# An early weight chunk in the place of near keys and values, and the last down-projection chunk summed in two banks of its own

## What was changed

Chunk 15 gets no ring slot. It is loaded, ahead of chunk 18, into `early_chunk`, which lies on `kT0` and `v0` (near keys and values, written later), once the gMLP's layer norm has read its gains there (`vln_ready`). Chunks 16 to 18 and later head chunks move to other slots: 16 after 3, 17 after 4, 18 after 5, 20 after 6, 22 after 8, 24 after 10, 19 after 12, 21 after 7, 26 after 13, 27 after 14; 28 and 29 follow 16 and 17 as before. The last chunk of the down projection is summed in banks 2 and 3, 256 columns each; VectorE adds bank 6 to x3 ahead of it, and then adds each half of the last chunk.

```diff
+EARLY = 2 * block_of("k", 0) + 1
+HEAD_SLOTS = dict(zip((EARLY + 1, EARLY + 2, EARLY + 3, EARLY + 5, EARLY + 4, EARLY + 6), (3, 4, 5, 6, 0, 7)))
-OUT_SLOTS = [c % RING for c in range(OWN_CHUNKS[-1] - 3, OWN_CHUNKS[-1] + 1)]
-AFTER_HEAD = OUT_SLOTS + [c % RING for c in range(OWN_CHUNKS[-1] + 1, 2 * V_BLOCKS[0])] + \
+OUT_SLOTS = [8, 9, 10, 11]
+AFTER_HEAD = OUT_SLOTS + [1, 2, 3, 4] + \
...
-FULL[N_CHUNKS - 1] = ("down_done", 1)
+FULL[N_CHUNKS - 1] = ("down_done", 2)
...
+            with ExitStack() as early:
+                early_chunk = alloc(early, "early_chunk", [P, CHUNK])
             kT0 = alloc(head, "kT0", [P, PAIRS, N0])
             v0 = alloc(head, "v0", [P, 2, W])
...
-            for c in range(OWN_CHUNKS[-1] + 1, 2 * V_BLOCKS[0]):
-                chunk(c)
+            chunk(EARLY - 1)
+            chunk(EARLY + 1)
+            chunk(EARLY + 2)
+            sp.wait_ge(vln_ready, 2)
+            load(early_chunk[:], w_all[CHUNK_AT[EARLY]:CHUNK_AT[EARLY + 1]].rearrange("(p n) -> p n", n=CHUNK), early_loaded)
...
+                if c < N_CHUNKS - 1:
+                    for i in range(2):
+                        ins = both_halves(6, h1T[:, m, OWN * i:OWN * i + OWN], [w[:, i, 0:W], w[:, i, W:D]],
+                                          m == 0 and i == 0, m == NF // 2 - 2 and i == 1)
+                    ins.then_inc(chunk_done, 1)
+                    continue
                 for i in range(2):
-                    if c == N_CHUNKS - 1 and i == 1:
+                    if i == 1:
                         pe.wait_ge(last_row_loaded, 16)
-                    ins = both_halves(6, h1T[:, m, OWN * i:OWN * i + OWN], [w[:, i, 0:W], w[:, i, W:D]],
-                                      m == 0 and i == 0, m == NF // 2 - 1 and i == 1)
-                ins.then_inc(down_done if m == NF // 2 - 1 else chunk_done, 1)
+                    for n in range(2):
+                        ins = both_halves(2 + n, h1T[:, m, OWN * i:OWN * i + OWN],
+                                          [w[:, i, W * e + 256 * n:W * e + 256 * (n + 1)] for e in range(2)], i == 0, i == 1, 256)
+                        if i == 1:
+                            ins.then_inc(down_done, 1)
...
-            v.wait_ge(down_done, 1)
+            v.wait_ge(*used(N_CHUNKS - 2))
+            link(v.tensor_tensor(y_out, x3[:], ps[:, 6, :], ALU.add))
             for n in range(2):
                 half = slice(n * 256, (n + 1) * 256)
-                v.tensor_tensor(y_out[:, half], x3[:, half], ps[:, 6, half], ALU.add).then_inc(y_done, 1)
+                v.wait_ge(down_done, n + 1)
+                v.tensor_tensor(y_out[:, half], y_out[:, half], ps[:, 2 + n, 0:256], ALU.add).then_inc(y_done, 1)
```

More of the change, by code:

```diff
@@ L137 @@
 SLOTS = EXTRA_0 + EXTRA
-V_FIRST, V_LAST = ([(2 * b + e) % RING for b in V_BLOCKS] for e in range(2))
-OUT_SLOTS = [c % RING for c in range(OWN_CHUNKS[-1] - 3, OWN_CHUNKS[-1] + 1)]
-AFTER_HEAD = OUT_SLOTS + [c % RING for c in range(OWN_CHUNKS[-1] + 1, 2 * V_BLOCKS[0])] + \
+EARLY = 2 * block_of("k", 0) + 1
+HEAD_SLOTS = dict(zip((EARLY + 1, EARLY + 2, EARLY + 3, EARLY + 5, EARLY + 4, EARLY + 6), (3, 4, 5, 6, 0, 7)))
+V_FIRST, V_LAST = ([HEAD_SLOTS[2 * b + e] for b in V_BLOCKS] for e in range(2))
+OUT_SLOTS = [8, 9, 10, 11]
+AFTER_HEAD = OUT_SLOTS + [1, 2, 3, 4] + \
     [RING, RING + 1, RING + 2, EXTRA_0 + 1, EXTRA_0 + 2, EXTRA_0 + 3] + OUT_SLOTS[0:2] + \
@@ L149, in raw_slot @@
 def raw_slot(c):
+    if c in (EARLY, C_D0):
+        return None
     if c < C_OUT:
-        return c % RING
-    if c == C_D0:
-        return None
+        return HEAD_SLOTS.get(c, c % RING)
     n = c - C_OUT
@@ L159, in place @@
 def place(s):
-    return (11, 8, 0, 1, 3, 10, 5, 2, 7, 4, 9, 6)[s] if s < RING else s
+    return (4, 5, 0, 1, 2, 3, 10, 11, 8, 9, 6, 7)[s] if s < RING else s
 TAILED = (C_F0_GATE[2][2], C_F0_UP[2][1], C_F0_UP[2][2], C_F0_UP[2][3])
@@ L383, in build @@
             sem(n) for n in ("cdo_done", "x3_ready", "pair_done", "x3T_ready", "h1T_ready", "y_done"))
-        pair_used, first_parts_loaded, tails_loaded = sem("pair_used"), sem("first_parts_loaded"), sem("tails_loaded")
+        pair_used, first_parts_loaded, tails_loaded, early_loaded = (
+            sem(n) for n in ("pair_used", "first_parts_loaded", "tails_loaded", "early_loaded"))
         bank_full = {"pair_used": pair_used, "proj_done": proj_done, "gate_done": gate_done, "up_done": up_done, "cd_done": cd_done,
@@ L402, in raw @@
         def raw(c):
+            if c == EARLY:
+                return early_chunk
             return slots_all[:, place(raw_slot(c)), 0:chunk_size(c)]
@@ L427, in raw_ready @@
                 return tails_loaded, 16 * len(TAILED)
+            if c == EARLY:
+                return early_loaded, 16
             return loaded[raw_slot(c)], 16 * (slot_use(c) + 1)
```

## The computation

```python
def mixer_ab(h, w_in, ..., w_out):                 # layer 0
    proj = h @ w_in                                # 1024 x 5632: u, v (gMLP), then q, k, v of 3 groups
    ...                                            # gMLP gating, three dilated attentions
    return jnp.concatenate([a_out, b_out], axis=-1) @ w_out

def swiglu(h, w_gate, w_up, w_down):               # w_down: 2816 x 1024
    return (jax.nn.silu(h @ w_gate) * (h @ w_up)) @ w_down

for layer in range(2):
    x = x + (mixer_ab if layer == 0 else mixer_cd)(rms_norm(x, ...), ...)
    x = x + swiglu(rms_norm(x, ...), ...)
return x
```

## Baseline

| | |
|---|---|
| time, median of 3 runs | 380.8 us (379.18 to 441.26) |
| profiled execution, its own time | 379.81 us |
| its span, slowest core (6) | 378.0 us; the cores 374.8 to 378.0 us |
| TensorE matmul busy | 367.9 us, 97% |
| VectorE, ScalarE busy | 35%, 29% |
| main queue | 115.20 MB, 93.3% of 16 DMA engines' span |
| data rate by slices of 9.45 us | 31 GB/s in slice 9; 235 to 283 in slices 19 to 21; 316 to 369 in most others |
| TensorE's waits for weight loads in the last product, core 6 | 3.7 us, 4 times |
| the same, cores 0, 3, 4, 7 | 1.6, 0.7, 0.9, 3.2 us |

### One profiled run, no edit

How to read it: one execution, slowest core, us unless ns; L and a number is a source line. 1 busy time by engine, 2 the same in 40 slices (tenths; PEclk the granted TensorE clock), 3 DMA queues, 4 the chain that set the end, 5 groups by cost and what they waited for, 6 DMA issues and landing times.

```text
span 378.0 us, 9050 instructions; the slowest of 8 cores (374.8 to 378.0 us)
## 1 busy us (share of the span) xinstructions
PE 367.9 (97%) x3987; PEld 234.4 (62%) x3987; DVE 131.2 (35%) x312; ACT 109.0 (29%) x236; POOL 51.3 (14%) x83
## 2 busy tenths in 40 slices
PE   8999999999999999999999999999999999999965
PEld 8998799833787578887566654455555553334311
DVE  3768892280593653221211010200237842000000
ACT  3855812521563553222310200110318320011000
POOL 1010392035085000000000000000008400000000
PEclk9999999999999999999999999999999999999999
DMA  7999999909999999998999999999999999999991
GB/s 173 237 284 293 335 346 348 330 31 316 303 339 342 336 318 369 338 329 235 283 279 335 342 336 341 349 340 329 330 337 347 335 341 338 336 331 331 337 329 57
DMA packets 22918, 116.13 MB, mean 307 GB/s; under 512 B 3488, under 2 KB 4736, under 8 KB 12384
## 3 DMA queue, kind: packets, MB, share of 16 engines
q1 hardware_dynamic: 22592, 115.20, 93.3%
q10 hardware_dynamic: 288, 0.36, 0.3%
HBM read 115.29 MB, written 0.26 MB: 306 GB/s over the span
## 4 chain that ended last, share of the span: by engine, by line
PE 81%; DMA 12%; SPq 3%; DVE 2%; ACT 1%; issue 1%; DVEq 0%
PE ps L1305 33%; DMA slots<-w_all 12%; PE ps L1558 9%; PE ps L1253 6%; PE ps L1058 5%; PE ps L1060 5%; PE ps L1059 5%; PE ps L1069 4%; PE ps L1520 4%; PE ps L1271 3%; SPq L564 3%; PE ps L1283 1%; PE ps L1590 1%; PE ps L1216 1%; PE ps L1221 1%
## 5 line engine op out<-in xcount | busy, mean ns | idle before, releaser
L1305 PE MATMUL ps<-slots,xT_g 128*32 128x256 f32 x1152 | 63.8, 380 | 0.0
L1305 PEld LDWEIGHTS ps<-slots,xT_g 128*32 128x32 f32 x1152 | 36.7, 110 | 24.4 <-issue 1.0
L1058 PE MATMUL ps<-w_hi,xg 128*128 128x512 f32 (+1 forms) x108 | 43.9, 407 | 0.0
L1060 PE MATMUL ps<-w_lo,xg 128*128 128x512 f32 (+1 forms) x108 | 42.7, 395 | 0.0
L1059 PE MATMUL ps<-w_hi,xg 128*128 128x512 f32 (+1 forms) x108 | 42.6, 395 | 0.0
L1558 PE MATMUL ps<-slots,x3T 128*64 128x512 f32 (+1 forms) x192 | 38.8, 559 | 0.0
L1305 PE MATMUL ps<-slots,cat 128*32 128x512 f32 (+1 forms) x384 | 32.8, 488 | 0.0
L1305 PE MATMUL ps<-slots,hT 128*32 128x256 f32 x528 | 29.1, 379 | 0.0
L1060 PEld LDWEIGHTS ps<-w_lo,xg 128*128 128x128 f32 (+1 forms) x108 | 27.2, 252 | 2.4
L1059 PEld LDWEIGHTS ps<-w_hi,xg 128*128 128x128 f32 (+1 forms) x108 | 27.3, 253 | 2.1
L1058 PEld LDWEIGHTS ps<-w_hi,xg 128*128 128x128 f32 (+1 forms) x108 | 27.3, 252 | 2.1
(11 more groups left out here) (180 smaller groups left out, 411.8 us busy)
## 6 DMA issues: line engine op xcount, KB each, us to landing
slots<-w_all SPq DMA_DIRECT2D x82, 1024.0 KB, 16.8
slots<-w_all SPq DMA_DIRECT2D x13, 768.0 KB, 21.2
slots<-w_all SPq DMA_DIRECT2D x18, 512.0 KB, 16.0
slots<-w_all SPq DMA_DIRECT2D x12, 256.0 KB, 8.2
slots<-w_all SPq DMA_DIRECT2D x6, 384.0 KB, 7.2
xT<-xT_d SPq DMA_DIRECT2D x8, 256.0 KB, 7.2
v<-rows_d SPq DMA_DIRECT2D x1, 512.0 KB, 8.7
xres<-xres_d SPq DMA_DIRECT2D x4, 96.0 KB, 18.9
```

Of the source, the lines that this page charges most:

```text
L1058: pe.matmul(o, x_hi, hi, start=first, stop=False)
L1060: return pe.matmul(o, x_hi, lo, start=False, stop=last)
L1305: ins = pe.matmul(o, x[:, k, G * r:G * (r + 1)], columns_of(j), start=first, stop=last, skip_group_check=True)
```

## A guess before measuring

It took TensorE, hardly idle up to 360 us, and at the end the weight stream as the bounds. From 379.9 us it took 0.6 us for the stream and 0.4 us for the end: 378.9 us, range 377.0 to 380.5 us.

## Measured

Change in run time: -0.3%.

The kernel after the change took 379.31 us as the median of 22 runs (377.99 to 399.42), the kernel before 389.84 us (379.18 to 441.26). Eleven executions before and six after were disturbed (near 400 us, one 441 us) and are left out of every ratio and mean that follows. The ratio after to before is 0.997, with a 95% interval of 0.9958 to 0.9983. That is 0.3% or 1.1 us faster (0.6 to 1.6 us), and far within 2%. The profiled execution after took 380.0 us, its span on the slowest core (7) is 378.2 us, and the cores lie between 373.4 and 378.2 us.

What follows compares the result with a forecast made beforehand.

Steps and rivals of the forecast that it cites:

- The hole and the lead: From 76 to 84 us the weight stream idles; one more chunk under way before it puts later loads 3.1 us ahead.
- The place where the lead is lost: Near 175 us slots come free by TensorE's attention progress and almost nothing is queued, so a stream ahead dries up.
- What survives of it: Near 175 us only 0.5 us of queue can be cut, a bit more on other cores; counted as 0.6 us gained.
- The end is led by the stream: At the kernel's end the weight stream leads: products start after an idle 1.15 us that a load ended.
- The end's term: At the last down chunk, one of two half additions, 0.38 us, leaves the path; TensorE's total stays; counted as 0.4 us.
- The whole lead arriving: Rival at the end of the stream: all 3.1 us kept, plus 0.4 us, giving 376.4 us; no chance of its own.
- the way to no gain: Stream dries up completely near 175 us; two extra semaphores and small products eat the half addition: 380.0 us; no own chance.

Runs made afterwards that it cites:

- one-wait end: The kernel before with the last chunk in two banks, but VectorE waits for both halves of the last products before its first half addition; ratio 1.0002 to the kernel before.

## Looking back

### Why the prediction was partly right and where it was wrong

**The size of the change held, by luck.** I forecast 378.9 us, 1.0 us below the kernel before, as 0.6 us from the weight stream and 0.4 us from the end. Measured was 0.3%, 1.1 us (0.6 to 1.6 us). But the split between the two terms was wrong: the stream's part alone brought nothing, and the end's part alone 1.6 us (0.6 to 2.5 us). One term was too large and the other, by the timed runs, too small, so the sum is no proof of the reasons.

**The main cause of the outcome.** The large part of the change, the early weight chunk, fills a hole in the stream of loads and brings nothing: with it alone the kernel took 0.9993 of the time before (0.9968 to 1.0018). The small part, the new end (last chunk in two banks, last addition in two steps), carries the gain: with it alone the kernel took 0.9959 (0.9933 to 0.9984), and with the first half addition held back until the second half's products are done, 1.0002 (0.9986 to 1.0018).

**The hole and the lead: right, the size somewhat high.** I expected one more 1 MB chunk to be under way before the hole at 76 to 84 us, a lead of 3.1 us at 340 GB/s. After the change the eight cores did on average 2.2 us more of transfer there, and 0.4 us more from 84 to 90 us.

**The place where the lead is lost: right.** I expected it to run dry near 175 us, because a load issued then landed in 3.6 us with next to nothing ahead of it. From 170 to 190 us the eight cores transferred 2.6 us less than before (1.9 and 0.7 us), which is as much as they had gained.

**What survives of it: wrong.** This is the step that failed: "only 0.5 us of queue can be cut; other cores have a bit more; I count 0.6 us". It took the queue that can be cut at the first narrow place for time saved at the end, and did not ask whether the stream runs dry again behind it. The queue was cut by about that much: the mean over the eight cores of the shortest landing near 175 us fell from 4.3 to 3.7 us. Yet the term should have been about 0. With the early chunk alone, the ratio's interval reaches from 1.2 us faster to 0.7 us slower, and the mean of the eight cores' spans lay 0.2 us above the kernel before (0.1 us below to 0.5 us above).

There are further narrow places. With the load of a 1 MB chunk left out near 100 us, another lead of 3.1 us, the DMA share of the eight cores fell by 2.5 us of transfer between 110 and 130 us, and the ratio was 0.995. With one left out behind 190 us it fell by 2.0 us from 240 to 246 us, where SyncE waits for slots that the first SwiGLU's last gate and up products release in pairs; TensorE still waited up to 3.0 us for loads at the end, and the ratio was 0.9951. This place was visible before the change, as a share of 0.67 in 244 to 246 us on one core. With one left out behind 250 us no core waited for a load at the end, the ratio was 0.994 (0.992 to 0.996), and the mean of the cores' spans lay 2.5 us below that of the kernel before (373.9 against 376.4 us), where the one behind 190 us and the one near 100 us had brought 1.8 and 1.4 us and the new end without any lead 1.2 us. What isn't shown is where the early chunk's own remainder is lost: with it alone the share from 240 to 246 us was no lower than before (0.97 against 0.91), and the loss at 170 to 190 us already covers all that was gained.

**The end is led by the stream: right, for loads behind 250 us.** The run with a load left out there shows it, and its limit: of a lead of 3.1 us about 1.3 us arrive (2.5 less the 1.2 us of the new end, which was timed on another chip), then TensorE's own pace rules; on the slowest core its last 10 chunks are computed in one unbroken run of 17.40 us.

**The end's term: the mechanism right, the size open.** I counted one half addition, 0.38 us. From the first weight load for the last 512 KB row to the end of the additions the traces show 1.88 to 1.91 us before and 1.55 to 1.60 us with the new end, so 0.3 us. The timed gain of the end alone is 1.6 us (0.6 to 2.5 us). With the first half addition held back the ratio's gain was gone, but the mean of the cores was still 0.5 us below its kernel before, of 1.2 us with the new end alone. What the rest is isn't shown: the kernel before timed against itself gave 1.0004 (0.9979 to 1.0029), which shows no offset between builds but leaves room for 1 us. Falls of TensorE's clock near the end, which were rarer with the new end (10 of 56 executions against 33 of 58), may be part of it; this was not tested.

**The rivals.** The whole lead arriving (376.4 us) was wrong, and I had put it aside for the right reason. Of the way to no gain (380.0 us), the first half came true, the stream's lead brought nothing; the second did not, as two more semaphores and smaller products did not eat the half addition.

### What to carry to other kernels

A lead of a prefetch stream is worth much only behind the last place where the stream waits for free buffers with an empty queue. Walk the stream from the end backwards, by DMA share in windows of 2 us and by time from issue to landing, until the first such place; whatever is loaded earlier moves the end little. Here, by mean of the cores, the early chunk at 80 us brought nothing, a load left out near 100 us 0.2 us beyond the new end, one behind 190 us 0.6 us, and one behind 250 us 1.3 us. A stretch that is fully loaded can still be such a place: from 110 to 120 us the share was 1.00, and 0.82 once a load ahead of it was left out. Leaving out one load at several places is a cheap way to find it, before any buffer is rearranged.

### What the runs showed of the hardware

- TensorE's clock can fall within the last few products. After the change core 7 waited 2.18 us for a load at 367.7 us, and its last run of products took 5.35 us where the others' took 3.66 us: 1.7 us on the slowest core. Its windows show the granted clock between the full 2.4 GHz and half of it, 1.2 GHz:

```profile
370.00:372.00 2.00, 2.00 (x8) 0.64 (x10) 0.00 (x0) 0.00 (x0) 0.00 (x0) 0.80 0.06 25
372.00:374.00 2.00, 2.00 (x12) 1.15 (x10) 0.69 (x1) 0.00 (x0) 0.00 (x0) 0.50 0.00 0
```

- The weight loads of core 7 show when it fell. The first products after the wait still ran at the full clock (0.14 us for two weight loads), and the half clock came 1.4 us into the run (0.24 us):

```profile
370.82 0.14 PEld L1570 LDWEIGHTS ps<-slots,h1T 128*64 128x64 f32 x2 [0.28 <-issue]
371.27 0.24 PEld L1570 LDWEIGHTS ps<-slots,h1T 128*64 128x64 f32 x2 [0.31 <-DMA slots<-w_all]
```

- The Trainium skill (TensorE: Matmul & The Clock Gate, section "HAM oscillation — how this bites in real kernels") describes how a wait for a transfer lets the clock drop, so that the next burst of products starts at half rate. The trace agrees on the half rate behind a wait (0.50), but not on the start: here the drop came within the burst.
- This makes the slowest core's time a lottery. In the executions of the kernel before that were timed beside the two parts alone, 17 of 25 had a core with a mean clock below 0.998, and the cores below it averaged 379.4 us against 377.2 us for the others. With the new end alone it was 1 of 12. On the other chip it was 5 of 14 for the kernel before, 8 of 11 for the same kernel built again and 4 of 12 with the one-wait end. Over all kernels it was 33 of 58 executions with the old end and 10 of 56 with the new one in two steps. So such falls were rarer with the new end, and they may be part of why it gains more than the 0.3 us of the traces: in executions without one, the new end alone is 0.5 us below the kernel before (380.1 against 380.6 us), which with 11 and 8 executions can't be told from nothing. Why the falls are rarer isn't shown.
